# First stage of a decoder layer on 8 cores: squares of x in place, norm at the eviction, zero matmuls ahead

**Profiler page.** One profiled execution on the slowest core, in us unless ns is written; L12 is line 12 of the kernel. 1 busy time (PEld: TensorE's weight loads), 2 busy tenths in 40 slices (PEclk: granted clock), 3 DMA queues, 4 the chain that ended last, 5 costly groups with the idle time before them and its releaser, 6 DMA issues.

```text
span 928.6 us, 8330 instructions; the slowest of 8 cores (918.8 to 928.6 us)
## 1 busy us (share of the span) xinstructions
PE 757.0 (82%) x3574; PEld 379.2 (41%) x3574; DVE 190.3 (20%) x318; ACT 137.9 (15%) x228; POOL 38.0 (4%) x20
## 2 busy tenths in 40 slices
PE   3599999999999999999999998666666756666665
PEld 2466464556574888545534432111111211111111
DVE  3944542323223322330001111000000000000001
ACT  5513220313222222210001010000000000000000
POOL 1800000000000000140000000000000000000000
PEclk9889999999999999999999999999999999999999
DMA  8915686999687999999999999999999999999992
GB/s 271 332 56 183 205 288 182 326 338 337 210 282 219 344 335 341 336 337 337 342 337 336 342 340 339 335 336 343 339 338 337 339 341 338 339 341 341 331 343 91
DMA packets 39924, 281.56 MB, mean 303 GB/s; under 512 B 4560, under 2 KB 5200, under 8 KB 5840
## 3 DMA queue, kind: packets, MB, share of 16 engines
q1 hardware_dynamic: 39600, 278.94, 89.2%
q10 hardware_dynamic: 288, 2.10, 0.7%
HBM read 280.50 MB, written 0.52 MB: 303 GB/s over the span
## 4 chain that ended last, share of the span: by engine, by line
PE 49%; DMA 42%; DVE 5%; issue 1%; SPq 1%; POOL 1%; ACT 1%; DVEq 0%; POOLq 0%
DMA ring<-w_stream 39%; PE acc L742 15%; PE key L803 4%; PE key L805 4%; PE key L804 4%; PE key L950 3%; PE key L966 3%; PE fold L900 3%; DMA x_raw<-x_all 2%; DVE xg_lo L1268 2%; PE acc L739 1%; DMA memg<-mem_all 1%; PE aux L881 1%; PE aux L882 1%; PE aux L880 1%
## 5 line engine op out<-in xcount | busy, mean ns | idle before, releaser
L742 PE MATMUL acc<-ring,hid 128*64 128x512 f32 x512 | 125.0, 611 | 70.4 <-DMA ring<-w_stream 68.0
L742 PE MATMUL acc<-ring,normT 128*64 128x512 f32 (+1 forms) x576 | 128.0, 577 | 54.6 <-DMA ring<-w_stream 54.6
L803 PE MATMUL key<-xg_hi,w_hi 128*128 128x512 f32 x192 | 80.1, 417 | 28.6 <-DVE ring_low L1341 28.6
L742 PEld LDWEIGHTS acc<-ring,hid 128*64 128x64 f32 x512 | 32.2, 137 | 161.4 <-DMA ring<-w_stream 119.1
L742 PEld LDWEIGHTS acc<-ring,normT 128*64 128x64 f32 x576 | 37.3, 136 | 140.0 <-DMA ring<-w_stream 80.6
L742 PE MATMUL acc<-ring,h_ext 128*64 128x512 f32 x384 | 88.9, 600 | 0.0
L1090 ACT ACTIVATE part<-acc 128x512 f32<-128x512 f32 (+2 forms) x26 | 15.2, 585 | 462.8 <-PE acc L742 455.2
L804 PE MATMUL key<-xg_lo,w_hi 128*128 128x512 f32 x192 | 78.0, 406 | 0.0
L805 PE MATMUL key<-xg_hi,ring_low 128*128 128x512 f32 x192 | 77.9, 406 | 0.0
L803 PEld LDWEIGHTS key<-xg_hi,w_hi 128*128 128x128 f32 x192 | 38.1, 198 | 42.1 <-DVE ring_low L1341 26.9
L742 PEld LDWEIGHTS acc<-ring,h_ext 128*64 128x64 f32 x384 | 25.0, 136 | 48.8 <-issue 47.9
(11 more groups left out here) (215 smaller groups left out, 670.1 us busy)
## 6 DMA issues: line engine op xcount, KB each, us to landing
ring<-w_stream SPq DMA_DIRECT2D x256, 1024.0 KB, 32.8
x_raw<-x_all SPq DMA_DIRECT2D x4, 1024.0 KB, 16.4
x_nat<-x_rows SPq DMA_DIRECT2D x4, 1024.0 KB, 16.1
memg<-mem_all ACTq DMA_DIRECT2D x2, 1024.0 KB, 15.3
x_ext<-x_own SPq DMA_DIRECT2D x1, 608.0 KB, 16.7
out<-normT SPq DMA_DIRECT2D x2, 256.0 KB, 2.1
dist<-tables SPq DMA_DIRECT2D x1, 256.0 KB, 19.9
select<-tables SPq DMA_DIRECT2D x1, 256.0 KB, 17.0
```

The lines of the kernel that those rows point to most:

```text
L742: ins = nc.tensor.matmul(bank[acc][e * TOK:(e + 1) * TOK, 0:half], src[:, k, :], w[:, e * half:(e + 1) * half], start=k == 0, stop=k == nk ...
L803: nc.tensor.matmul(bank[f"key{m}"][:], hi, xg_hi[:, k, :], start=k == 0, stop=False)
```

**Timings so far.**

| what | value |
|---|---|
| time, median of 3 runs | 932.1 us (930.21 to 988.9) |
| profiled execution: its own time | 930.41 us |
| profiled execution: span of the slowest core | 928.6 us |
| spans of the eight cores | 918.8 to 928.6 us |
| busy share: PE, DVE, ACT, POOL | 82%, 20%, 15%, 4% |
| moved by DMA | 281.56 MB, mean 303 GB/s |
| chain that ended last: PE, DMA, DVE | 49%, 42%, 5% |

**Computes.**

```python
h = rms_norm(x, norm_mix[l])                      # x: (1, 512, 2048) float32
z = h @ w_in[l]
aq, ak, av, mqk, mv, mo, mi, mf, ga, gm = split_cols(z)
att = diff_attention(aq, ak, av, lam, slopes)     # 8 heads, causal, ALiBi
mqk = silu(causal_conv(mqk, conv_w[l], conv_b[l]))
hm = mlstm(mq, mk, mv, mi + b_igate, mf + b_fgate)
y = sigmoid(ga) * (att @ w_attn_br) + sigmoid(gm) * (hm @ w_mlstm_br)
x = x + y @ w_out
x = x + cross_attention(rms_norm(x, norm_cross), rms_norm(mem, norm_mem)) @ w_co
x = x + square(relu(rms_norm(x, norm_mlp) @ w_up)) @ w_down
return rms_norm(x, norm_final)
```

**Patch.** Squares are written over the chunk of x that they come from, and VectorE adds the chunks (`x_sum`); GpSimd adds nothing in this stage and clears `q_maps` instead. The own rows enter their matmuls with their gain only; the reciprocal root, one per row, is the scale of the copy out of the accumulator. The split of x is ordered by halves of a chunk, and each part of it is signalled on its own. The first loads stand in another order, and five loads of tables are two. Ten matmuls on zeros and one small activation stand ahead of the first loads' use.

```diff
-LATER = {"x_sq1": 1, "mweight1": 3, ...
+LATER = {"x_sum0": 1, "mweight1": 3, ...
+WARM = 10
...
     def build(self):
-        for c in range(2):
-            self.add("x_in", c)
-            self.split(2 * c + 1)
-        for c in range(2):
-            self.add("x_sq", c)
-        self.add("x_in", 2)
-        self.split(5)
-        self.add("own_sq")
-        self.add("x_in", 3)
-        for c in range(2, 4):
-            self.add("x_sq", c)
-        self.keys(0, 0, {GROUPS - 2: [("own_norm",)]})
+        for g in range(GROUPS):
+            c, half = divmod(g, 2)
+            self.add("x_in", c, half)
+            if g == 5:
+                self.add("x_sq", 1)
+            if half:
+                self.split(g)
+            if g == 1:
+                self.add("x_sq", 0)
+            if g == 5:
+                self.add("x_sum", 0)
+        self.add("x_sq", 2)
+        self.add("own_sq")
+        self.add("x_sq", 3)
+        for part in range(1, 4):
+            self.add("x_sum", part)
+        self.keys(0, 0)
         for q in range(4):
             self.add("gates", q)
-            if q == 1:
-                self.add("x_sums")
+        self.add("x_sums")
         self.add("key_out", 0)
-        self.later += [("lam",), ("conv", 0), ("conv", 1), ("silu", 0), ("silu", 1), ("x_rs",), ("gate_sum",)]
+        self.add("own_norm")
+        self.later += [("lam",), ("x_rs",), None, ("conv", 0), ("conv", 1), ("silu", 0), ("silu", 1), ("gate_sum",)]
...
# SyncE: order of the first loads
-vec, x_raw0, ring0, x_raw1, ring1, x_ext, x_raw2, x_raw3, wif_raw, dist, ident, fold_eye, ones, select, lam_in
+vec, x_raw0, ring0, x_raw1, x_raw2, ring1, x_raw3, x_ext, wif_raw, dist, masks, lam_in
-                elif freed == "x_sq1":
-                    sp.wait_ge(xg_ready, 2)
-                    sp.wait_ge(x_sq_ready, 2)
+                elif freed == "x_sum0":
+                    sp.wait_ge(x_summed, 1)
...
# GpSimd
-            for c in range(4):
-                pool.wait_ge(x_sq_ready, c + 1)
-                nc.gpsimd.tensor_tensor(x_sq[c % 2][:, 0:2, :], x_sq[c % 2][:, 0:2, :], x_sq[c % 2][:, 2:4, :], ALU.add)
-                ins = nc.gpsimd.tensor_tensor(x_part[c % 2][:], x_sq[c % 2][:, 0, :], x_sq[c % 2][:, 1, :], ALU.add)
-                if c:
-                    ins = nc.gpsimd.tensor_tensor(x_part[c % 2][:], x_part[0][:], x_part[1][:], ALU.add)
+            pool.wait_ge(own_ss, 1)
+            nc.gpsimd.memset(q_maps[:], 0.0).then_inc(maps_cleared, 1)
...
# TensorE
+            pe.wait_ge(cleared, 1)
+            for _ in range(WARM):
+                nc.tensor.matmul(bank["acc1"][:], logf_rows[:, 0:P], logf_rows[:], start=True, stop=True)
...
-                    nc.tensor.matmul(bank["aux0"][:, 0:EXT], ones[:], ss_ext[:], start=True, stop=True)
+                    for e in range(2):
+                        nc.tensor.matmul(bank["aux0"][e * TOK:(e + 1) * TOK, 0:1], ss_ext[:, 0:TOK], ones[:, 0:1], start=True, stop=True)
+                    nc.tensor.matmul(bank["aux0"][0:EXT, 1:2], ss_ext[:], ones[:, 0:1], start=True, stop=True)
...
-                        pe.wait_ge(xg_ready, k // 4 + 1)
+                        pe.wait_ge(xg_ready, k + 1)
...
# ScalarE
+            act.wait_ge(cleared, 1)
+            nc.scalar.activation(a_ss[0:TOK, 0:1], logf_rows[:, 0:1], ACT.Copy)
...
-                    if c >= 2:
-                        act.wait_ge(x_part_ready, c - 1)
-                    nc.scalar.activation(x_sq[c % 2][:], x_raw[c][:], ACT.Square)
+                    act.wait_ge(xg_ready, 4 * c + 4)
+                    nc.scalar.activation(x_raw[c][:], x_raw[c][:], ACT.Square)
...
+                    root = 1.0
+                    if n < FIRST["abr"]:
+                        act.wait_ge(own_rs, 1)
+                        root = rs_rows[0:rows, 1:2] if OWN[n][0] == "mq" else rs_rows[:, 0:1]
-                    nc.scalar.activation(part[n % 2][0:rows, 0:cols], bank[acc][0:rows, 0:cols], ACT.Copy)
+                    nc.scalar.activation(part[n % 2][0:rows, 0:cols], bank[acc][0:rows, 0:cols], ACT.Copy, scale=root)
...
# VectorE
                     nc.vector.tensor_reduce(ss_ext[:], sq_ext[:].rearrange("p k t -> p t k"), AX, ALU.add).then_inc(own_ss, 1)
-                    nc.vector.memset(q_maps[:], 0.0)
-                    step_on(tt(h_ext[:], x_ext[:], across(vec[:, V_MIX:V_MIX + KD], EXT), ALU.mult))
+                    tt(h_ext[:], x_ext[:], across(vec[:, V_MIX:V_MIX + KD], EXT), ALU.mult).then_inc(h_ready, 1)
...
-                    step_on(nc.vector.reciprocal(rs_ext[:], rs_ext[:]))
-                    tt(h_ext[:], h_ext[:], down_tiles(rs_ext[:], KD), ALU.mult).then_inc(h_ready, 1)
+                    nc.vector.reciprocal(rs_rows[:, 0:1], rs_rows[:, 0:1])
+                    nc.vector.reciprocal(rs_rows[0:EXT, 1:2], rs_rows[0:EXT, 1:2]).then_inc(own_rs, 1)
...
+                elif step == "x_sum":
+                    # 0: x_raw0 += x_raw1; 1: x_raw2 += x_raw3; 2: x_raw0 += x_raw2, each 128 x 2048
+                    # 3: x_raw0[:, 0:2] += x_raw0[:, 2:4]; the ones matmul of x_sums reads both halves that are left
```

More of the change, by code:

```diff
@@ L55 @@
 EARLY = 6
-LATER = {"x_sq1": 1, "mweight1": 3, "keys": 3, "w_split": 1, "mix3": 1, "mix7": 1, "mix11": 1, "mix15": 1, "memory": 1,
+LATER = {"x_sum0": 1, "mweight1": 3, "keys": 3, "w_split": 1, "mix3": 1, "mix7": 1, "mix11": 1, "mix15": 1, "memory": 1,
          "branches": 2, "x1": 1, "cmix": 1}
-PASSING = {"x_sq1": 1, "mweight1": 2, "w_split": 1}
+PASSING = {"x_sum0": 1, "mweight1": 2, "w_split": 1}
 SLOTS = EARLY + sum(LATER.values())
 GROUP = 2
+WARM = 10
 GROUPS = KD // GROUP
@@ L229, in own, with keys @@
                 self.unfolded = n
-    def keys(self, b, through, before={}):
+    def keys(self, b, through):
         col = C_MK + 256 * b if b < 2 else C_K + 256 * (b - 2)
@@ L239, in keys @@
                 self.split(min(g + AHEAD, (through + 1) * GROUPS - 1))
-                for step in before.get(g % GROUPS, ()):
-                    self.add(*step)
                 self.add("key", b, u, group, unit=unit)
@@ L422, in hybrid_layer @@
     vec = place("vec", [P, N_VEC])
-    ident, fold_eye, ones = place("ident", [P, P]), place("fold_eye", [P, TOK]), place("ones", [P, P])
-    select = place("select", [P, 4, P])
+    masks = place("masks", [P, 2 * P + TOK + 4 * P])
+    ident, fold_eye, ones = masks[:, 0:P], masks[:, P:P + TOK], masks[:, P + TOK:2 * P + TOK]
+    select = masks[:, 2 * P + TOK:].rearrange("p (s t) -> p s t", s=4)
     rx = region(2 * 4 * KD * EXT)
@@ L434, in hybrid_layer @@
     lam_sign = place("lam_sign", [P, 1])
-    var_ext, rs_ext = place("var_ext", [P, EXT]), place("rs_ext", [P, EXT])
+    var_rows, rs_rows = place("var_rows", [P, 2]), place("rs_rows", [P, 2])
     var_own, rs_own, ss_own = (place(n, [P, TOK]) for n in ("var_own", "rs_own", "ss_own"))
@@ L467, in hybrid_layer @@
     x_raw = [place(f"x_raw{c}", [P, 4, SEQ], r2 + 8 * KB * c) for c in range(4)]
-    x_part = part
     kT = place("kT", [P, 4, SEQ], r2)
@@ L478, in hybrid_layer @@
     r3 = region(24 * KB)
-    x_sq = [place(f"x_sq{b}", [P, 4, SEQ], start) for b, start in enumerate((rs, r3 + 9 * KB))]
     dist = place("dist", [P, SEQ], r3)
@@ L502, in hybrid_layer @@
     ring += [place(f"ring{EARLY + s}", [P, UNIT], start) for s, start in enumerate(late)]
-    ring_low += [place(f"ring_low{EARLY + s}", [P, UNIT], start, F32R) for s, start in enumerate(late[:LATER["x_sq1"] + LATER["mweight1"]])]
+    ring_low += [place(f"ring_low{EARLY + s}", [P, UNIT], start, F32R) for s, start in enumerate(late[:LATER["x_sum0"] + LATER["mweight1"]])]
     assert cursor[0] <= nc.sbuf_usable_end, cursor[0]
@@ L517, in hybrid_layer @@
     x_loaded = [sem(f"x_loaded{c}") for c in range(4)]
+    maps_cleared = sem("maps_cleared")
     nat_loaded = [sem(f"nat_loaded{c}") for c in range(4)]
@@ L522, in hybrid_layer @@
     act_step, dve_step, cleared = sem("act_step"), sem("dve_step"), sem("cleared")
[L523 to L526, removed]
+    own_sq, own_ss, own_sd, own_rs, h_ready = (sem(n) for n in ("own_sq", "own_ss", "own_sd", "own_rs", "h_ready"))
+    x_sq_ready, x_summed, xg_hi_ready, xg_ready, x_sd, rs_ready = (
+        sem(n) for n in ("x_sq_ready", "x_summed", "xg_hi_ready", "xg_ready", "x_sd", "rs_ready"))
     split_hi, split_lo, group_used = sem("split_hi"), sem("split_lo"), sem("group_used")
@@ L595, in load, with load_x @@
                 sp.dma_start(dst, src).then_inc(done, 16)
-            load(vec[:], params, vec_loaded)
+            def load_x(c):
+                load(x_raw[c][:].rearrange("p k t -> p (k t)"), x_all[c], x_loaded[c])
             for u in range(len(PLAN.units)):
[L600 to L603, removed]
+                if u == 0:
+                    load(vec[:], params, vec_loaded)
+                    load_x(0)
+                    load(ring[0][:], w_stream[0], w_loaded[0])
+                    load_x(1)
+                    load_x(2)
```

(91 more changed lines are left out.)

**Effect.** Run time went down by 1.1%.

The changed kernel takes 922.3 us (median of 10 runs, 920.4 at the lowest) against 932.4 us before; the ratio is 0.989, with a 95% interval of 0.988 to 0.991. The forecast was 916.5 us: it moved the right way, but by 10.1 us instead of 15.9. Some executions ran about 2 to 6% longer, at a lower granted clock on the cores of one die; the ratios and the times of the experiments leave these out.

A forecast was written before the change was run, and what follows sets the result against it. TensorE waiting for operands, not yet the weight stream, was taken as the bound. Own rows 16.3 us earlier were counted as 15 to 16 at the end: 932.1 - 15.6 = 916.5 us, 8 in 10 between 911 and 923.

The forecast's parts named there:

- step on the zero matmuls: Ahead of the first key matmul: the zero matmuls end some microseconds before it and cost 1 us at most.
- the forecast's sum: First stage on TensorE: start at 14.5 us, key matmuls, gates, sums and starvation put the own rows at about 47.5 us.
- starvation between chunks: First key block: TensorE waiting for operands between chunks of x, allowed 2 us.
- The sums: TensorE's work on the sums in the first stage, ahead of the own rows, put at about 1.5 us.
- The price of the residuals: VectorE, first stage: each residual costs 0.69 us throughout, so sixteen take 11 us instead of 20.8.
- the time of the last split: First key block: its last split is made at 32 to 34 us instead of 46.20.
- The sums of squares: VectorE, first stage: about 2.8 us for 2048 columns, mostly behind the last split, only one ahead of it.
- That time won early carries to the end: From own rows to kernel end: releases and weight stream move along, so 15 to 16 us of 16.3 remain.
- The strongest way to the other side: Stream already full behind 300 us, sums of squares delay key eviction: nothing won, about 936 us; no chance of its own.

**Why the gain came, and why it was 10 us and not 16.**

**The main cause of the gain is shown: GpSimd no longer adds the squares beside VectorE.** In the kernel before, VectorE's residual operations (two inputs in SBUF) took between 0.74 and 2.90 us each, and the last split of the first key block was made at 46.2 us. With GpSimd's adds cut to a few columns and the order of all steps kept, all sixteen took 0.74 to 0.75 us, the split came at 36.0 us, the own rows began at 52.5 us instead of 62.9 (mean of the cores), and the kernel took 921.0 and 921.7 us. That is about as much as the whole change gained (932.4 to 922.3 us), whose other parts about cancel, as the next points show. On the slowest cores TensorE's two pauses in the first key block shrank with it from 4.62 and 6.74 us to 0.74 and 3.16 us. A long pause cost more than itself: behind the pause of 6.74 us key matmuls were 0.43 us apart until 52.7 us, at a granted clock of 0.50, and 0.23 us apart after it. The Trainium skill, "SBUF — State Buffer", section "Who interferes with whom", has it that a VectorE instruction with two inputs in SBUF contends with a GpSimd instruction that reads SBUF, and one with a single input, outside the two-port modes, does not. The traces agree on both: besides the residuals, the one-input reduction of the own rows took 2.39 us beside GpSimd's adds and 2.40 us without them.

**The forecast's step on the zero matmuls failed: "end some microseconds ahead of the first real one; I give them 1 us at most".** No duration had been put on them. They are float32, the trace has two passes for each, and each pass took 0.87 us: twenty passes from 1.31 to 18.74 us, which ran past the first operands (about 12.8 us) by nearly 6. With the stage now bound by TensorE, that delay went through to the end. Without the zero matmuls the first key matmul started at 13.3 us, the own rows began at 47.7 us in the mean, and the kernel took 916.2 us, 0.984 of the kernel before where the changed kernel took 0.989. Five of them instead of ten, over at 10.2 us, cost nothing (915.4 and 916.0 us). So the change without this part gains about 15 us, and this part gives back about 5.

**That the rest of the forecast's sum then fits is in part luck.** Own rows were forecast at 47.5 us, from a start at 14.5 us, 22 us of key matmuls at 0.23 us each, and 2 us of starvation between chunks. Without the zero matmuls the start was at 13.3 us, there was no starvation at all, and the key block took 24.7 us, since the first nine or so matmuls were 0.43 us apart. The slow start, which the sum left out, took the place of the starvation that did not come. The sums, with the small matmuls of the own rows' norm behind them, took 2.2 us and not 1.5.

**The zero matmuls did not raise the clock either.** The forecast had not asked whether they would. Twenty passes over 64 of the array's 128 rows all ran at 0.87 us, twice the 0.43 us of the own rows' passes at a granted clock of 1.00; the first nine or so key matmuls behind them were 0.43 us apart, as they were in the kernel before and without any leading matmuls, and the later ones 0.23 us. These 0.43 us are the spacing that went with a granted clock of 0.50 behind the long pause, so the durations show the level of 1.2 GHz. The granted clock in the profile's rows reads 1.00 over all of this first stretch, so here the durations and not that column tell the level. Over 128 rows the same twenty passes took 11.1 us and the key matmuls were 0.23 us apart nearly from the first on, whether the operands were zeros or ones (one run each, on another chip), and the own rows began at 45.9 and 45.8 us in the mean. The Trainium skill, "TensorE: Matmul & The Clock Gate", section "Part 1: The HAM clock gate (the 'warmup' mystery)", says that the default state is the throttled one and that the array's activity releases it. The traces agree with that for passes over all 128 rows; 17.4 us of back-to-back passes over half of them released nothing.

**The price of the residuals was right; the time of the last split fits only by help of the zero matmuls.** The forecast had 11 us for the sixteen residuals and measured were four times 2.74 us. It had the last split at 32 to 34 us, and it came at 32.84 us. But on the way ScalarE waited 1.10, 2.16 and 1.70 us on the slowest core for TensorE, held up by the zero matmuls, to free the split weights; without the zero matmuls these waits were gone and the last split came at 30.2 us. The sums of squares were a little cheaper than forecast, 2.28 us for 2048 columns instead of 2.8.

**That time won early carries to the end was right.** The own rows began earlier in the mean of the cores by 2.3 us with their own work alone moved back, 10.4 us in the changed kernel, 10.4 us with GpSimd's adds cut and 15.3 us without the zero matmuls; the ends came 1.4 us (not clear of noise), 10.1, about 10 and about 15 us earlier. The weight stream is full behind 300 us (a DMA share of 1.00), but the work reaches that stretch earlier by as much: the last of the 16 copies into `mixed` began at 372.4 us on core 4 before and at 360.8 us after.

**The strongest way to the other side did not come.** It had the sums of squares hold up the key eviction; in the changed kernel three of the four stand behind the last split, and TensorE did not wait for them: gates, sums and own rows follow on each other within half a microsecond.

**The place of the own rows' work was minor as long as GpSimd added.** With that work alone moved behind the last split the kernel took 0.9985 of its time (0.997 to 1.0005): the last four residuals, beside GpSimd's adds, then took 9.04 us instead of 7.75. The rest of the way, from 52.5 us with the adds cut to 47.7 us without zero matmuls, is in the traces mainly the pauses left ahead of the last groups (3.16 us the longest) and the slow matmuls behind them. Which part of the change removed these, the place of the own rows' work, the halves of a chunk or the order of the loads, was not tried apart.

**What to carry to other kernels.**

Before giving GpSimd "free" adds, look at what VectorE reads meanwhile: here eleven adds off the critical path made VectorE's two-input operations on it up to four times as long, and taking them away was worth about 10 us. Count filler work in passes at the slow clock and end it before the first real operands; in a stage that TensorE bounds, what stands beyond is paid nearly in full (here 5.1 us at the first key matmul and 4.8 us at the own rows, in the mean of the cores). Here filler over 64 rows did not raise the clock and filler over 128 rows did; read from the durations of the first real matmuls whether yours does.

**What the runs showed of the hardware.**

Float32 matmuls over 64 rows, back to back for 17.4 us, left TensorE at 1.2 GHz (0.87 us a pass of 512 columns); over 128 rows the twenty passes took 11.1 us and the clock was up. Zeros did as well as ones. The granted clock that the profile gives was 1.00 for the first 25 us of all these kernels, also where the durations show the lower level; behind a later pause of 6.74 us it read 0.50, with key matmuls 0.43 us apart.

VectorE's residual, with two inputs in SBUF, took 0.74 us alone and up to 2.90 us beside GpSimd's adds; its reduction, with one input, took 2.39 us beside them and 2.40 us without.
